# One attention layer of an eight-core encoder: scores of each 64-row half against its own 128 keys

**Trace summary.** How to read it: one execution, slowest core, us unless ns; L and a number is a source line. 1 busy time by engine, 2 the same in 40 slices (tenths; PEclk the granted TensorE clock), 3 DMA queues, 4 the chain that set the end, 5 groups by cost and what they waited for, 6 DMA issues and landing times.

```text
span 524.3 us, 5376 instructions; the slowest of 8 cores (502.5 to 524.3 us)
## 1 busy us (share of the span) xinstructions
PE 497.1 (95%) x2102; PEld 392.0 (75%) x2102; DVE 343.1 (65%) x349; ACT 273.5 (52%) x306; POOL 69.0 (13%) x67
## 2 busy tenths in 40 slices
PE   5989979999999999999999999969899899999995
PEld 5868766676678777878787788757767788888884
DVE  2665669655244876766665555569975798777762
ACT  4563465534133575644645534565674776666640
POOL 4022238584001400000000000210000100000000
PEclk9888878888688899999999999989889988888887
DMA  8997796876442558956556566317956199999901
GB/s 254 245 298 219 235 274 242 223 209 200 161 160 81 164 202 245 350 207 234 202 201 217 194 231 240 90 71 227 322 173 241 29 350 330 347 342 349 341 34 41
DMA packets 21385, 115.07 MB, mean 219 GB/s; under 512 B 4784, under 2 KB 4912, under 8 KB 8816
## 3 DMA queue, kind: packets, MB, share of 16 engines
q1 hardware_dynamic: 21360, 114.73, 66.4%
HBM read 114.19 MB, written 0.52 MB: 219 GB/s over the span
## 4 chain that ended last, share of the span: by engine, by line
PE 73%; DVE 8%; DMA 6%; ACT 4%; SPq 4%; POOL 2%; issue 2%; DVEq 0%; POOLq 0%; ACTq 0%
PE ps L501 45%; PE ps L508 17%; DMA raw<-weights 5%; DVE WL L1047 2%; PE ps L602 2%; ACT WH L843 2%; PE ps L604 2%; PE ps L587 1%; DMA h_own<-x_own 1%; PE ps L616 1%; SPq L370 1%; PE ps L615 1%; PE ps L617 1%; PE ps L781 1%; ACT xn_own L858 1%
## 5 line engine op out<-in xcount | busy, mean ns | idle before, releaser
L1047 DVE TENSOR_TENSOR WL<-raw,WH 128x2048 fp32r<-128x2048 f32 x98 | 223.3, 2288 | 95.1 <-ACT WH L843 95.1
L843 ACT ACTIVATE WH<-raw 128x2048 fp32r<-128x2048 f32 x98 | 187.3, 1913 | 110.1 <-PE ps L501 77.6
L501 PE MATMUL ps<-WH,XS 128*128 128x512 f32 (+1 forms) x496 | 135.5, 418 | 0.2
L501 PEld LDWEIGHTS ps<-WH,XS 128*128 128x128 f32 x496 | 101.7, 210 | 20.7 <-issue 0.9
L501 PE MATMUL ps<-WL,XS 128*128 128x512 f32 (+1 forms) x248 | 71.3, 413 | 0.0
L501 PE MATMUL ps<-WH,HS 128*128 128x512 f32 x240 | 65.1, 418 | 0.0
L501 PEld LDWEIGHTS ps<-WL,XS 128*128 128x128 f32 x248 | 50.8, 207 | 10.0
L501 PEld LDWEIGHTS ps<-WH,HS 128*128 128x128 f32 x240 | 49.6, 207 | 9.9
L508 PE MATMUL ps<-WH,XS 128*128 128x512 f32 (+1 forms) x160 | 47.0, 419 | 5.7 <-DVE v_halo L1112 5.0
L508 PE MATMUL ps<-WL,XS 128*128 128x512 f32 (+1 forms) x160 | 44.6, 403 | 0.0
L508 PEld LDWEIGHTS ps<-WH,XS 128*128 128x128 f32 x160 | 30.8, 203 | 14.9 <-DVE v_halo L1112 5.9
(11 more groups left out here) (163 smaller groups left out, 466.3 us busy)
## 6 DMA issues: line engine op xcount, KB each, us to landing
raw<-weights SPq DMA_DIRECT2D x98, 1024.0 KB, 7.6
g_pre<-gains SPq DMA_DIRECT2D x4, 512.0 KB, 7.0
bias<-b_in SPq DMA_DIRECT2D x8, 256.0 KB, 14.9
ln<-ln_gb SPq DMA_DIRECT2D x8, 256.0 KB, 10.5
g_post<-gains SPq DMA_DIRECT2D x4, 512.0 KB, 10.2
raw<-weights SPq DMA_DIRECT2D x2, 512.0 KB, 9.0
h_own<-x_own SPq DMA_DIRECT2D x1, 512.0 KB, 6.3
g_q<-gains SPq DMA_DIRECT2D x1, 512.0 KB, 10.3
```

The lines of the kernel that those rows point to most:

```text
L501: mm = nc.tensor.matmul(dst, own_part(x, k, part), w[u % NW][:, slot * width:(slot + 1) * width], start=k == first, stop=k == last)
L843: nc.scalar.activation(WH[i % NW][:, :], raw[r][:, :], ACT.Copy).then_inc(w_hi, 1)
L1047: nc.vector.tensor_tensor(WL[i % NW][:, :], raw[raw_use(i)[0]][:, :], f(WH[i % NW][:, :]), ALU.subtract).then_inc(w_lo, 1)
```

**Starting point.**

| | us |
|---|---|
| median of 3 runs | 510.28 (509.94 to 510.33) |
| profiled execution, span of its slowest core, core 4 | 524.3 |
| the same execution, span of core 2, the slowest of die 0 | 509.0 |
| core 0, core 1, core 3 | 505.5, 503.0, 502.5 |

**Computes.**

```
s = einsum('bnckgd,bnmkd->bnkgcm', q, k_band) * scale      # chunk n of 64 rows; m: 128 keys
s = where(valid, s, -1e30)                                 # chunk 0 has no chunk ahead of it
mx = maximum(max(s, -1), sink)
p = exp(s - mx)
p = p / (sum(p, -1) + exp(sink - mx))
o = einsum('bnkgcm,bnmkd->bnckgd', p, v_band)
return o @ w_o
```

**Change tried.** The scores are computed per chunk against only the 128 keys that it sees. `kT` holds two overlapping windows of 128 keys, one for each chunk, `val[c]` the 128 value rows of chunk c; for this the halo keys and values are kept in partitions 64 to 127. A score matmul contracts 64 rows of g and writes a 64x128 tile in partitions of c: sixteen matmuls per part, and two parts j of eight heads instead of four of four. The mask is put into PSUM by TensorE, one matmul of 512 columns contracting a single row for each g, ahead of the scores that accumulate on it; the maximum and the exponentials read PSUM. The values need no zeros and are four matmuls of 256 columns contracting 128 keys, one for each c and g, into 64 partitions each. The transposes back are eight per part, all 128 wide. The orders of the three queues change with it; the sinks are laid out for the new parts.

```diff
-            def scores(tp):
-                for g in range(NKV):
-                    d = slice(g * HEAD, (g + 1) * HEAD)
-                    for i in range(2):
-                        mm = nc.tensor.matmul(ps[:, SCORES[tp][g], i * TOK:(i + 1) * TOK], qT[d, 2 * tp + i, :], kT[d, :],
-                                              start=True, stop=True)
+            def mask_rows(j):
+                pe.wait_ge(attn_loaded, 16 * 5)
                 for g in range(NKV):
+                    row = slice(g * HEAD, g * HEAD + 1)
+                    nc.tensor.matmul(ps[:, SCORES[j] + g, :], mask_t[row, 0:P], mask_t[row, P:P + BANK], start=True, stop=False)
+
+            def scores(j):
+                for i in range(4):
+                    for c in range(2):
+                        for g in range(NKV):
+                            d = heads_of(g)
+                            mm = nc.tensor.matmul(ps[chunk(c), SCORES[j] + g, i * P:(i + 1) * P], qT[d, 4 * j + i, chunk(c)],
+                                                  kT[d, c, :], start=False, stop=i == 3)
                 mm.then_inc(s_full, 1)
...
-                for g in range(NKV):
-                    nc.tensor.matmul(dst, vz_own[g][:, :], pT[:, g, ts, :], start=g == 0, stop=False)
-                for g in range(NKV):
-                    mm = nc.tensor.matmul(dst[:, :, 0:HALO], vz_halo[g][:, :], pT_halo[:, g, ts, :], start=False, stop=g == NKV - 1)
+                for c in range(2):
+                    for g in range(NKV):
+                        dst = ps[heads_of(g), OUT_T[j], :].rearrange("p (t m) -> p t m", t=4)[:, :, chunk(c)]
+                        mm = nc.tensor.matmul(dst, val[c][:, heads_of(g)], pT[:, g, 4 * j:4 * j + 4, chunk(c)], start=True, stop=True)
                 mm.then_inc(o_full, 1)
...
             def first_scores():
                 queries(0)
+                mask_rows(0)
                 pe.wait_ge(k_copied, 1)
                 pe.wait_ge(q_copied, 1)
                 scores(0)
-                scores(1)
 
             slab_own(S_Q + 1, U_Q + 2, XQ, midway=first_scores)
             keep_warm(TR, WARM_QUERIES)
             queries(1)
+            mask_rows(1)
+            pe.wait_ge(q_copied, 2)
+            scores(1)
             probs_back(0)
+            values(0)
+            keep_warm(2, WARM_OUT)
+            out_units(0)
             probs_back(1)
-            pe.wait_ge(q_copied, 2)
-            scores(2)
-            values(0)
-            scores(3)
-            keep_warm(0, WARM_OUT)
-            out_units(0)
-            probs_back(2)
-            probs_back(3)
-            keep_warm(0, WARM_OUT)
+            keep_warm(2, WARM_OUT)
             values(1)
-            keep_warm(0, WARM_OUT)
+            keep_warm(2, WARM_OUT)
             out_units(1)
...
-            exps(0)
-            exps(1)
+            exps(0, 0)
+            exps(0, 1)
             queries(1)
             copy_probs(0)
+            exps(1, 0)
+            out_hi(0)
+            exps(1, 1)
+            hi(U_O + 2)
             copy_probs(1)
-            hi(U_O + 2)
             hi(U_O + 3)
-            out_hi(0)
-            exps(2)
-            exps(3)
+            out_hi(1)
             hi(U_G1)
-            copy_probs(2)
-            copy_probs(3)
             hi(U_G1 + 1)
-            out_hi(1)
...
-                for g in range(NKV):
-                    nc.vector.tensor_tensor(prob[:, tp, 2 * g:2 * g + 2, :],
-                                            ps[:, SCORES[tp][g], 0:2 * TOK].rearrange("p (h m) -> p h m", h=2),
-                                            mask_t[:, :].unsqueeze(1).to_broadcast([P, 2, TOK]), ALU.add).then_inc(s_masked, 1)
-                dve.wait_ge(s_masked, 2 * tp + 2)
-                nc.vector.reduce_max(a_max[:, tp, :], prob[:, tp, :, :], AX_X).then_inc(s_max, 1)
+                nc.vector.reduce_max(a_max[:, tp, :], ps[:, SCORES[tp]:SCORES[tp] + 2, :].rearrange("p b (h m) -> p b h m", h=4),
+                                     AX_X).then_inc(s_max, 1)
...
             lo(U_Q + 2)
-            lo(U_Q + 3)
             dve.wait_ge(v_placed, 1)
             maxima(0)
-            maxima(1)
+            lo(U_Q + 3)
             queries(1)
             normalise(0)
+            lo(U_O)
+            maxima(1)
+            lo(U_O + 1)
+            out_lo(0)
             normalise(1)
-            lo(U_O)
-            lo(U_O + 1)
-            maxima(2)
-            out_lo(0)
-            maxima(3)
-            normalise(2)
-            normalise(3)
             lo(U_O + 2)
             lo(U_O + 3)
             out_lo(1)
```

More of the change, by code:

```diff
@@ L161, in build_trunk @@
     XQ = sb("XQ", [P, KT, 2 * P], F32R, at=at_hs)
[L162 removed]
+    prob = sb("prob", [P, 2, NT, P], at=at_hs + 8 * KB)
     pT = sb("pT", [P, NKV, NT, P], at=at_hs + 20 * KB)
@@ L173, in build_trunk @@
     qrot = [sb(f"qrot{r}", [P, BANK], at=at_u + 2 * KB * r) for r in range(2)]
-    kT = sb("kT", [P, TOK], at=at_uh)
+    kT = sb("kT", [P, 2, P], at=at_uh)
     krot_own = sb("krot_own", [P, P], at=at_uh + KB)
-    krot_halo = sb("krot_halo", [HALO, P], at=at_uh + KB + KB // 2)
-    vz_own = [sb(f"vz_own{g}", [P, P], at=at_uh + 2 * KB + g * KB // 2) for g in range(NKV)]
-    vz_halo = [sb(f"vz_halo{g}", [HALO, P], at=at_uh + 3 * KB + g * KB // 2) for g in range(NKV)]
+    krot_halo = sb("krot_halo", [P, P], at=at_uh + KB + KB // 2)
+    val = [sb(f"val{c}", [P, P], at=at_uh + 2 * KB + c * KB // 2) for c in range(2)]
+    shift_kv = sb("shift_kv", [P, 2 * P], at=at_uh + 3 * KB)
     at_t = here()
@@ L227, in build_trunk @@
                                                for name in ("y_ssq", "y_ms", "y_rstd", "h_ssq", "h_ms", "h_rstd")]
[L228 to L234, removed]
+    a_max = sb("a_max", [P, 2, NT])
+    a_neg = sb("a_neg", [P, 2, NT])
+    a_off = sb("a_off", [P, 2, NT])
+    a_snk = sb("a_snk", [P, 2, NT])
+    a_sum = sb("a_sum", [P, 2, NT])
+    a_den = sb("a_den", [P, 2, NT])
+    a_inv = sb("a_inv", [P, 2, NT])
     assert place["at"] <= nc.sbuf_usable_end, place["at"]
@@ L320, in hid_hs, with chunk, heads_of @@
         return dst.rearrange("p (b k) t -> p b k t", b=2) if e < N_U else dst
-    SCORES = ((0, 2), (4, 5), (1, 3), (6, 7))
-    OUT_T = (2, 3)
+    SCORES = (2, 0)
+    OUT_T = (6, 7)
+    def chunk(c):
+        return slice(c * CHUNK, (c + 1) * CHUNK)
+    def heads_of(g):
+        return slice(g * HEAD, (g + 1) * HEAD)
     with nc.Block() as block:
@@ L766, in probs_back @@
[L766 to L773, removed]
@@ new lines, in probs_back, with values @@
+            def probs_back(j):
+                pe.wait_ge(p_ready, j + 1)
+                for g in range(NKV):
+                    for i in range(4):
+                        mm = nc.tensor.transpose(ps[:, SCORES[j] + g, i * P:(i + 1) * P], prob[:, j, 4 * g + i, :], ident[:, :])
+                    mm.then_inc(p_tr, 1)
+            def values(j):
+                pe.wait_ge(p_copied, 2 * j + 2)
+                pe.wait_ge(v_placed, 1)
+                for c in range(2):
+                    for g in range(NKV):
+                        dst = ps[heads_of(g), OUT_T[j], :].rearrange("p (t m) -> p t m", t=4)[:, :, chunk(c)]
+                        mm = nc.tensor.matmul(dst, val[c][:, heads_of(g)], pT[:, g, 4 * j:4 * j + 4, chunk(c)], start=True, stop=True)
@@ L1434 @@
         own = np.arange((2 * c + 1) * CHUNK, (2 * c + 3) * CHUNK) % S
-        mask = np.zeros((P, TOK), np.float32)
-        mask[:CHUNK, 2 * CHUNK:] = before_zero
-        mask[CHUNK:, :CHUNK if c < CORES - 1 else 2 * CHUNK] = before_zero
+        mask = np.zeros((1, P + BANK), np.float32)
+        mask[0, CHUNK:P] = 1
+        if c == CORES - 1:
+            mask[0, P:].reshape(4, 2, CHUNK)[:, 0] = before_zero
         in_maps.append(dict(shared, x_own=rows[own], x_halo=rows[halo], rope_own=rope_table(own), rope_halo=rope_table(halo),
```

83 lines of the change are left out of this document (39 added, 44 removed).

**Forecast.** Attention's chain of hand-overs in core 2 was taken to bound the kernel, the tail following the second projection block. First block 3.5 us earlier plus 1.0 block to block: 509.0 - 4.5 + 1.3 = 505.8 us; range 503.8 to 510.2.

**Effect.** The edit hardly moved the run time (-0.48%).

The changed kernel took 508.23 us (median of 20 runs, 507.03 to 540.03) against 510.49 us (median of 20, 509.21 to 535.77) for the kernel before, run beside it. The ratio is 0.9952, with a 95% interval of 0.9938 to 0.9966: 2.4 us faster (1.7 to 3.2). The direction was forecast and the time lies in the range, but the gain is about half of the 4.5 us in the sum. Now and then one die runs a whole execution at a lower granted clock; medians and highest times include such executions, the ratios leave them out.

A forecast was written before the change was run, and what follows sets the result against it.

The forecast's parts named there:

- the 2.2 us of half clock in the sum: Before the first projection block: core 2's clock fall costs 2.2 us, which the changed kernel no longer meets.
- the first block's 3.5 us: The first output-projection block in core 2 starts at 377.6 instead of 381.15 us, 3.5 us earlier.
- the half-clock rival: The half clock stays or comes elsewhere in the slowest core; the 2.2 us are lost again: 508.0 us, 20%.
- block to block: From first to second output-projection block: 11.9 us against 12.9, 1.0 us gained, weight copy and its residual last.
- pairs: Score rounds: the two row halves run side by side, 32 records in 1.75 us; 38% with no half clock.
- the four-tile rival: All four 64x64 score tiles run together: 0.9 us a round, 6.1 us gained, 504.2 us; 20%.
- Placing the values: VectorE: four memsets go and four 64-column copies become three of 128 columns; 0.1 us gained.
- the mask rows: TensorE, ahead of the scores: 0.86 us as a pair, costing nothing behind ScalarE's qT copy; alone 0.7 and 0.9 us.
- the walk: Step-by-step timeline in core 2's time: scores from 359.2, first projection block at 377.6, second at 389.5 us.
- The two new waits: VectorE idles about 1.2 us before the first maximum, TensorE about 1.2 before the second query slab's last low pass.
- The tail does not grow: After the second projection block: the tail's length stays unchanged, 108.8 us in core 2; the forecast is wrong if it grows.
- The one-tile rival: Score tiles run one at a time: 5.1 us more, 510.8 us, or 513 with the half clock; 14%.

The follow-up runs named there:

- the second profile of before: The kernel before, unchanged, profiled once more for all eight cores: 512.86 us.
- the two reordered kernels: The changed kernel with a round's score matmuls queued in pairs, both chunks one behind the other, or tile by tile: 509.48 and 510.69 us, one execution each.
- the second set: The changed kernel run once more, unchanged, against the kernel before on another chip: 509.17 us, ratio 0.9933.
- block delayed: The changed kernel with 46 more warm-up transposes ahead of the second projection block: 511.65 us, ratio 0.9986 to the kernel before.
- both orders: The changed kernel with the weight copy ahead of the probabilities' copies and the second weight residual ahead of the first maxima: 505.72 us, ratio 0.9869.
- three orders: "both orders" plus earlier output and weight copies on ScalarE and the output residual ahead of the weight's on VectorE: 503.94 us, ratio 0.9837.

**Why the prediction was half right.**

**Where it failed: the 2.2 us of half clock in the sum.** The prediction said of the first block's 3.5 us that "2.2 is the half clock that it no longer meets, if it does not", read from one fallen core. Filling the gap in the kernel before removed all falls and gained nothing (within 1.1 us), and the second profile of before has falls in its fastest core too. Half the cores fall in the kernel before, in the prediction's own trace cores 2 to 5, and the slowest one need not be among them; as a mean over the cores the term is 0.8 in the second profile and 1.1 in the first (29.97 and 30.33 less 29.2). And the falls did not end, which was the half-clock rival: it named an idle time of "up to 1" us before the block; the rows have 2.12 before the second one, and 3 of 8 cores fall there, 1.6 us each, 0.6 in the mean. The sum itself held this idling: of the measured 12.09 us from block to block 9.97 are not idle, so its 11.9 leaves 1.9. That rival's 508.0 is the forecast nearest to the 508.2 measured, but it is not what happened step by step, since its rounds were pairs.

**The score round was mis-sized, the other way.** The sum had pairs, 1.75 us; the rows have 1.04, close to the four-tile rival's 0.9, which had 20%. The row it was read from had two row halves only, and its order in the queue could not show column halves. The Trainium skill (TensorEngine Tiling (Array Packing), Key Properties) says that tiles operate independently, loads and matmuls alike; the trace agrees, with 1.04 us for four 64x64 tiles in turn, and the two reordered kernels show that this depends on the order in which they are queued. The prediction set that rule aside for the row it could see; the time by that rule was the better one for this step.

**Two small terms were off, one of them in sign.** Placing the values was to gain 0.1 us, and the mask rows were to cost nothing in pairs. VectorE, from the halo's keys and values to the first rope of the queries, before (core 2) and after (core 3):
```profile
352.99 0.41 DVE L1279 TENSOR_TENSOR kv_halo<-ps,shift 64x256 f32<-64x256 f32 x1
...
355.07 0.11 DVE L1289 MEMSET vz_own<- 128x64 f32 x1
...
355.68 0.16 DVE L1293 TENSOR_SCALAR neg_sink<-sink 128x16 f32<-128x16 f32 x1
355.75 0.68 DVE L1269 TENSOR_TENSOR qa<-ps,rope_o 128x512 f32<-128x512 f32 x1
```
```profile
353.38 0.43 DVE L1286 TENSOR_TENSOR kv_halo<-ps,shift_kv 64x256 f32<-64x256 f32 x1
...
355.69 0.22 DVE L1294 COPY val<-kv_halo 64x128 f32<-64x128 f32 x1
355.93 0.28 DVE L1295 COPY val<-ps 64x128 f32<-64x128 f32 x1
...
356.44 0.18 DVE L1297 TENSOR_SCALAR neg_sink<-sink 128x16 f32<-128x16 f32 x1
356.52 0.68 DVE L1276 TENSOR_TENSOR qa<-ps,rope_o 128x512 f32<-128x512 f32 x1
```
3.14 us instead of 2.76: 0.4 lost, in every core within 0.02 where this stretch has no other wait. Placing the values is the smaller part of it: the eight memsets and narrow copies (0.11 to 0.20 each) took 355.68 - 355.07 = 0.61 us, the three wider copies (0.22 to 0.28 each, two are shown) take 356.44 - 355.69 = 0.75. The other 0.24 us lie before them, in the halo addition and the rope of the keys (2.08 to 2.31); why is not shown. With the mask's 0.3 in the first round the scores start 0.6 us later than the walk had them (359.2, or 359.8 on core 3's time, which enters the stage 0.56 us later; they start at 360.36).

**What held.** The maximum takes 1.22 us as estimated, from PSUM too. The two new waits are there, 0.74 us before the first maximum and 1.07 before the last low pass (forecast 1.2 each; the first is shorter because the round is, less the mask's 0.3). Blocks are 12.09 us apart (forecast 11.9), with the weight copy and its residual last, as the chain shows. On core 3's time the forecast's first block is due at 378.16 and comes at 377.08; the four-tile rival's 16.8 us from the start of the scores (359.2) to the block (376.0) is met by all eight cores (16.72). The tail does not grow: 108.2 us without the fall, and its window reads 18.93 of 20 us busy at a DMA share of 1.00, much as in the earlier trace rows. The loads wait for VectorE's residuals as in the earlier trace rows. SyncE's waits in core 3:
```profile
SPq L367 <- DVE WL L1054: 140.0, 36, 15.5
```
And the gain is passed on about one for one, as "block delayed", "both orders" and "three orders" show within their intervals. The one-tile rival did not come; its terms as listed (0.7 + 0.9, 2 x 1.75, 0.5) add up to 5.6 us and not to its 5.1.

**The account.** Forecast 4.5 = 2.2 (half clock) + 1.3 (rest of the query part) + 1.0 (block to block). Measured in cores without the old falls: 2.2 for the query part and 0.8 between the blocks, less 0.6 for the new falls: 2.4, plus what the old falls cost, between 0 and the 0.8 to 1.1 of the mean. The runs have 2.4 (1.7 to 3.2), and 3.4 (2.0 to 4.8) in the second set. How much the old falls cost stays open, between nothing and about a microsecond.

**What to carry to other kernels.**

Read a wait or a half clock in all cores, and in more than one execution, before it goes into a sum: an event that only some cores meet can move the slowest-core time by less than it moves the core in which it was seen (here by at most 1.1 us for 2.0 or more). After a change to one engine's share, redo the orders of the queues: here five moved calls brought a further 4.9 us (8.3 instead of 3.4 on the same chip; 4.3 by the stage, 52.7 to 48.4), more than the change itself. What the same care would have brought in the kernel before was not tried. And queue small tiles in turn over all the array's parts, innermost, not one part at a time.

**What the runs showed of the hardware.**

- Four 64x64 tiles of float32 run side by side if queued in turn: 32 records of 128 columns in 1.04 us, in pairs 1.53, tile by tile 2.49. Scores reach the first projection block in 16.72 us in all eight cores, against 19.54 in the unfallen cores before.
- TensorE came out of the same 2.12 us of idling at full clock in five cores and dropped to the 1.2 GHz level within the next eight records in three (2.11 us in core 1, 3.68 in core 3); over six such executions it fell in 26 of 48 cores. With transposes of the identity in the gap, or with 0.18 us of idling, none of the 40 cores of five such kernels fell at this block. The transposes keep the clock although nothing is read of them.
- The two mask matmuls of 512 columns, one row contracted in each row half, take 1.06 us for their four records, which start in twos, 0.01 us apart and 0.53 us from two to two. One behind the other they would need 4 x 0.43 = 1.72 by the records of L781 in the earlier trace rows: they run side by side too, and contracting a single row saves nothing.
